# An eight-core decoder step: VectorE's order in the early phase, own-token work moved off GpSimd, packed masks, and later transposes in the forget heads

## The edit

In the early loop VectorE makes the low half of the prefix tile before (`prefix_low(j - 1)`) and of the value weights (`weights_low(j)`) after the scale factor of tile j instead of ahead of it. The sum of squares of the own tokens and their scaling go from GpSimd to VectorE, and TensorE's sum over partitions and ScalarE's root for them go from tile 5 to behind tile 6 and tile 7. The two masks arrive packed (bf16 pairs and bytes in 32-bit words), so that their conversions (one on GpSimd, one on VectorE) fall away. Convolution steps move from two own-forget steps to the value steps. In the forget heads, adaLN transposes and the transposes of the previous head go to the second column half, after two of its eight tiles.

```diff
-CONV_AT.update({t: 4 for kind in ("q", "fo") for t in range(POS[kind, 0, 0] + 2, POS[kind, NJ - 1, 0] + 3)})
+CONV_AT.update({t: 4 for t in range(POS["q", 0, 0] + 2, POS["fo", NJ - 1, 0] + 1)})
 for _t in V_AT:
-    CONV_AT.update({_t - 1: 20, _t: 15})
+    CONV_AT.update({_t - 1: 22, _t: 17})
...
+TURN_AT, TURN_MID = {}, {}
+MID_KT = 2
 for _n, _g in enumerate(ADA_GROUPS):
-    if _n >= NJ + 2:
+    if _g[-1] + 1 in F_AT[1:]:
+        TURN_MID[_g[-1] + 1] = [_n]
+    elif _n >= NJ + 2:
         TURN_AT.setdefault(_g[-1] + 2, []).append(_n)
-OWN_SUM_AT = 5
+XT_AT = 3
@@ TensorE
             def own_sum():
                 pe.wait_ge(const_ready, 1)
                 pe.wait_ge(x_summed, 1)
+                pe.wait_ge(mod_made, NJ)
                 mm(OWN_SUM, ones[:, :], row[:, :], start=True, stop=True).then_inc(own_summed, 1)
@@ f_pre_products
                     for kt in range(NJ):
+                        if i and kt == MID_KT:
+                            for n in TURN_MID.get(b, []):
+                                turn(n)
+                            for name, r, _ in MIDS_AT[b]:
+                                fill(name, r)
                         mm(FV[i][:, 0:PH], w_hi[:, hi, kt, :], hp_hi[:, kt, cols], start=kt == 0, stop=False)
...
-                    if i == 0:
-                        for name, r, _ in MIDS_AT[b]:
-                            fill(name, r)
@@ TensorE, early loop
-                if j == OWN_SUM_AT:
-                    own_sum()
...
                 elif j == NJ - 2:
                     for b in range(NJ, NJ + HH):
                         ada_products(b)
+                    own_sum()
@@ ScalarE, early loop
-                if j == OWN_SUM_AT - 2:
+                if j == XT_AT:
                     wait(xt_loaded, 16)
                     st.tell(A(hsq[:, :, :], xt[:, :, :], ACT.Square), x_squared)
-                if j == OWN_SUM_AT:
-                    wait(const_ready, 2)
-                    wait(own_summed, 1)
-                    st.tell(A(row2[:, :], OWN_SUM, ACT.Sqrt, bias=eps[:, :], scale=1.0 / D), own_root)
+            wait(const_ready, 2)
+            wait(own_summed, 1)
+            st.tell(A(row2[:, :], OWN_SUM, ACT.Sqrt, bias=eps[:, :], scale=1.0 / D), own_root)
@@ VectorE, early loop
             rows_out(0)
-            weights_low(0)
             wait(vec_head, 16)
             for j in range(NJ):
                 modulation(j)
                 st.settle()
                 st.tell(V.tensor_scalar(am[:, j, :], ...), am_made)
+                if j:
+                    prefix_low(j - 1)
+                weights_low(j)
                 if j < NJ - 1:
                     rows_out(j + 1)
-                wait(hp_hi_made, j + 1)
-                st.settle()
-                st.tell(V.scalar_tensor_tensor(hp_lo[:, j, :], xp[:, j, :], am[:, j, 0:1], ...), hp_split)
-                if j < NJ - 1:
-                    weights_low(j + 1)
-                if j == OWN_SUM_AT:
-                    wait(own_root, 1)
-                    st.tell(V.reciprocal(row2[:, :], row2[:, :]), own_inv)
+                if j == XT_AT + 2:
+                    wait(x_squared, 1)
+                    st.do(V.tensor_tensor(hsq[:, 0:4, :], hsq[:, 0:4, :], hsq[:, 4:8, :], ALU.add))
+                    st.settle()
+                    st.do(V.tensor_tensor(hsq[:, 0:2, :], hsq[:, 0:2, :], hsq[:, 2:4, :], ALU.add))
+                    st.settle()
+                    st.tell(V.tensor_tensor(row[:, :], hsq[:, 0, :], hsq[:, 1, :], ALU.add), x_summed)
             rows_out(NJ + HH - 1)
+            prefix_low(NJ - 1)
             modulation(NJ)
-            wait(h_normed, 1)
+            wait(own_root, 1)
+            st.do(V.reciprocal(row2[:, :], row2[:, :]))
+            st.settle()
+            st.do(V.tensor_tensor(h[:, :, 0:NT], xt[:, :, :], over_tiles(row2[:, :], NT), ALU.mult))
@@ VectorE, steps
-                    st.do(V.tensor_copy(masks[:, :, :], masks_wide[:, :, :]))
...
+                for n in TURN_MID.get(t, []):
+                    modulation(n)
                 for name, r, _ in MIDS_AT[t]:
                     fill(name, r)
@@ GpSimd: the three hsq adds, the product h = xt * row2 and the copy pm <- pm_wide are gone
```

More of the change, by code:

```diff
@@ L33 @@
 NY = EXT - HIST
+NPM = NPRE + 1 + HIST + 1
 FF = 2816
@@ L260 @@
 assert 0 < CONV_AT[F_AT[4]] < 30
-TURN_AT = {}
+TURN_AT, TURN_MID = {}, {}
+MID_KT = 2
 for _n, _g in enumerate(ADA_GROUPS):
-    if _n >= NJ + 2:
+    if _g[-1] + 1 in F_AT[1:]:
+        TURN_MID[_g[-1] + 1] = [_n]
+    elif _n >= NJ + 2:
         TURN_AT.setdefault(_g[-1] + 2, []).append(_n)
-OWN_SUM_AT = 5
+XT_AT = 3
 OA_AT = {POS["ga", HH * r + HH - 1, 0] + 2: r for r in range(2)}
@@ L358, in program @@
     assert place[0] - where["q"] >= size([P, NJ, HELD * P])
-    masks_wide = at("masks_wide", [P, LV + 1, P], I32, where["S"])
     att = new("att", [P, HH, P])
@@ L369, in program @@
     rs_pre = new("rs_pre", [P, NPRE])
-    pm = new("pm", [P, NPRE + 1 + HIST], BF16)
+    pm = new("pm", [P, NPM], BF16)
     gate = at("gate", [P, NJ, NO], F32, where["rs_pre"])
@@ L373, in program @@
     fp, dec = new("fp", [P, NPRE]), new("dec", [P, NPRE + 1])
-    pm_wide = at("pm_wide", [P, NPRE + 1 + HIST], F32, where["fp"])
     sum_pre = at("sum_pre", [P, NPRE], F32, where["fp"])
@@ L397, in program @@
     EARLY_V = Z[2:] + FV + M + Z[:1]
-    OWN_SUM = Z[OWN_SUM_AT % 2][:, 0:NT]
+    OWN_SUM = Z[1][:, 0:NT]
     MEAN_PRE = Z[0][:, 0:PT]
@@ L406, in program @@
     wv_hi_made, wv_split, v_last = sem("wv_hi_made"), sem("wv_split"), sem("v_last")
-    vec_head, own_inv, h_normed = sem("vec_head"), sem("own_inv"), sem("h_normed")
+    vec_head = sem("vec_head")
     cv_done, bv_made = sem("cv_done"), sem("bv_made")
@@ L420, in program @@
         sem("const_loaded"), sem("x2_loaded"))
-    pm_made, lb_made = sem("pm_made"), sem("lb_made")
+    lb_made = sem("lb_made")
     ident_loaded, const_ready = sem("ident_loaded"), sem("const_ready")
@@ L578, in _ @@
                     sp.dma_start(hist[:, :, :], hist_in).then_inc(hist_loaded, 16)
-                    sp.wait_ge(pre_root, 1)
-                    sp.dma_start(pm_wide[:, :], pm_in).then_inc(pm_loaded, 16)
+                    sp.dma_start(pm[:, :].bitcast(I32), pm_in).then_inc(pm_loaded, 16)
                 if b == M0 + 11:
-                    sp.dma_start(masks_wide[:, :, :], masks_in).then_inc(const_loaded, 16)
+                    sp.dma_start(masks[:, :, :].bitcast(I32), masks_in).then_inc(const_loaded, 16)
                     sp.dma_start(bmask[:, :], bmask_in).then_inc(const_loaded, 16)
@@ L676, in ada_products @@
                         pe.wait_ge(mod_made, n - 1)
-                        if b == OWN_SUM_AT + 2:
+                        if b == NJ + HH:
                             pe.wait_ge(own_root, 1)
@@ L1173, in taken @@
                         hs = heads(j // HH)
-                        wait(pm_made, 1)
+                        wait(pm_loaded, 16)
                         st.settle()
                         st.tell(V.tensor_tensor(ext[:, hs, 0:HIST], ext[:, hs, 0:HIST],
-                                                pm[:, NPRE + 1:].unsqueeze(1).to_broadcast([P, HH, HIST]), ALU.mult),
+                                                pm[:, NPRE + 1:NPRE + 1 + HIST].unsqueeze(1).to_broadcast([P, HH, HIST]), ALU.mult),
                                 halo_masked)
@@ L1424, in weights_low, with prefix_low @@
                 st.tell(V.tensor_tensor(wv_lo[:, j, :], wv_raw[:, j, :], wv_hi[:, j, :].bitcast(F32), ALU.subtract), wv_split)
+            def prefix_low(j):
+                wait(hp_hi_made, j + 1)
+                st.settle()
+                st.tell(V.scalar_tensor_tensor(hp_lo[:, j, :], xp[:, j, :], am[:, j, 0:1], hp_hi[:, j, :].bitcast(F32),
+                                               ALU.mult, ALU.subtract), hp_split)
             rows_out(0)
-            weights_low(0)
             wait(vec_head, 16)
@@ L1432, in _ @@
                 st.tell(V.tensor_scalar(am[:, j, :], mod[:, SC1 * NJ + j, :], 1.0, col(V_MIX, j), ALU.add, ALU.mult), am_made)
+                if j:
+                    prefix_low(j - 1)
+                weights_low(j)
                 if j < NJ - 1:
                     rows_out(j + 1)
-                wait(hp_hi_made, j + 1)
-                st.settle()
-                st.tell(V.scalar_tensor_tensor(hp_lo[:, j, :], xp[:, j, :], am[:, j, 0:1], hp_hi[:, j, :].bitcast(F32),
-                                               ALU.mult, ALU.subtract), hp_split)
-                if j < NJ - 1:
-                    weights_low(j + 1)
-                if j == OWN_SUM_AT:
-                    wait(own_root, 1)
-                    st.tell(V.reciprocal(row2[:, :], row2[:, :]), own_inv)
+                if j == XT_AT + 2:
[5 more added lines that the diff above has]
+                    st.tell(V.tensor_tensor(row[:, :], hsq[:, 0, :], hsq[:, 1, :], ALU.add), x_summed)
             rows_out(NJ + HH - 1)
```

(26 more changed lines are left out.)

## The computation

```python
def decoder_layer(x, c, s0, buf, ...):
    mod = silu(c) @ w_ada + b_ada
    sh1, sc1, g1, sh2, sc2, g2 = split(mod, 6)
    h = rmsnorm(x, norm_mix_w) * (1.0 + sc1) + sh1
    z = h @ w_in + b_in
    q_raw, f_raw, i_raw, og_raw, glu_a, glu_b, gate_a, gate_b = split(z)
    o_a, s_new = hgrn2_branch(q_raw, f_raw, i_raw, og_raw, lb, hgrn_norm_w, s0)   # f = lb + (1-lb)*sigmoid(f_raw)
    o_b, buf_new = conformer_conv_branch(glu_a, glu_b, buf, ...)                  # 31 taps, depthwise
    merged = concat([sigmoid(gate_a) * o_a, sigmoid(gate_b) * o_b]) @ w_out
    x = x + g1 * merged
    h2 = rmsnorm(x, norm_ffn_w) * (1.0 + sc2) + sh2
    gg, uu = split(h2 @ w_ffn_in)
    return x + g2 * ((silu(gg) * uu) @ w_ffn_out), s_new, buf_new
```

## The kernel as it stood

| what | value |
|---|---|
| time, median of 3 | 576.83 us (575.66 to 577.68) |
| the profiled execution's own time | 574.37 us |
| its span (core 0, the slowest; others from 562.4) | 572.6 us |
| PE busy | 535.6 us (94%) |
| PEld, DVE busy | 503.3 us (88%), 290.0 us (51%) |
| ACT, POOL busy | 127.0 us (22%), 54.7 us (10%) |
| PEclk in 40 slices of 14.3 us | `9998999999979999989999999999999999999999` |
| DMA, mean | 201 GB/s, 115.27 MB |
| chain that ended last | PE 71%, DVE 17%, DMA 5%, ACT 4%, issue 1% |

### Profiler output for the unedited kernel

The page is one execution under the profiler, slowest core; times in us unless marked ns, Lnnn a source line. Parts: engine busy times, 40 slices in busy tenths (PEclk is TensorE's granted clock), DMA queues, the critical chain, the costliest instruction groups (busy, mean ns, idle before and its releaser), DMA issues.

```text
span 572.6 us, 10948 instructions; the slowest of 8 cores (562.4 to 572.6 us)
## 1 busy us (share of the span) xinstructions
PE 535.6 (94%) x4544; PEld 503.3 (88%) x4544; DVE 290.0 (51%) x704; ACT 127.0 (22%) x233; POOL 54.7 (10%) x75
## 2 busy tenths in 40 slices
PE   2996899999979999989989999899999999999996
PEld 1765699999979998879979978899999999999995
DVE  2666324358967674888887776426222511111112
ACT  2343112132300201223232144442210200001000
POOL 0355101000121111200321110000000000000000
PEclk9998999999979999989999999999999999999999
DMA  7992769989980407813444124799999998887001
GB/s 214 327 302 69 213 181 303 334 264 290 114 201 1 148 1 223 297 61 121 148 148 137 59 102 148 224 312 325 326 319 346 332 332 292 276 262 263 1 1 38
DMA packets 36465, 115.27 MB, mean 201 GB/s; under 512 B 6080, under 2 KB 8000, under 8 KB 36416
## 3 DMA queue, kind: packets, MB, share of 16 engines
q1 hardware_dynamic: 36416, 114.57, 64.9%
HBM read 112.72 MB, written 1.84 MB: 200 GB/s over the span
## 4 chain that ended last, share of the span: by engine, by line
PE 71%; DVE 17%; DMA 5%; ACT 4%; issue 1%; SPq 0%; DVEq 0%; ACTq 0%
PE Z L662 43%; DVE y L1237 5%; DMA w_raw<-wall 3%; PE FV L754 3%; PE FV L736 3%; PE FV L756 2%; PE FV L755 2%; PE FV L738 2%; PE FV L737 2%; DVE dec L1373 2%; PE M L790 2%; PE Z L698 2%; PE Z L681 2%; PE M L698 1%; PE M L800 1%
## 5 line engine op out<-in xcount | busy, mean ns | idle before, releaser
L662 PE MATMUL Z<-h,w_raw 128*128 128x132 f32 (+2 forms) x768 | 95.9, 284 | 1.9 <-DVE mod L1126 1.9
L662 PEld LDWEIGHTS Z<-h,w_raw 128*128 128x128 f32 x768 | 94.3, 189 | 2.1 <-issue 2.1
L1237 DVE SCALAR_TENSOR_TENSOR y<-ext,vec,y 128x162 f32<-128x162 f32 x240 | 81.9, 408 | 0.4 <-ACT bvrow L984 0.3
L736 PE MATMUL FV<-hp_hi,w_hi 128*128 128x448 f32 x128 | 49.6, 388 | 0.0
L737 PE MATMUL FV<-hp_lo,w_hi 128*128 128x448 f32 x128 | 47.7, 373 | 0.0
L738 PE MATMUL FV<-hp_hi,w_lo 128*128 128x448 f32 x128 | 47.7, 373 | 0.0
L662 PE MATMUL Z<-h2n,w_raw 128*128 128x132 f32 x384 | 43.5, 276 | 0.0
L662 PEld LDWEIGHTS Z<-h2n,w_raw 128*128 128x128 f32 x384 | 43.4, 190 | 0.0
L681 PE MATMUL Z<-w_raw,crows 128*32 128x128 f32 x768 | 27.9, 284 | 12.2 <-DMA w_raw<-wall 11.7
L681 PEld LDWEIGHTS Z<-w_raw,crows 128*32 128x32 f32 x768 | 20.0, 112 | 18.6 <-issue 11.8
L754 PE MATMUL FV<-w_hi,hp_hi 128*128 128x256 f32 x112 | 33.3, 297 | 3.3 <-DVE w_lo L1108 3.3
(11 more groups left out here) (234 smaller groups left out, 853.7 us busy)
## 6 DMA issues: line engine op xcount, KB each, us to landing
w_raw<-wall SPq DMA_DIRECT2D x147, 512.0 KB, 6.8
w_more<-wall SPq DMA_DIRECT2D x45, 512.0 KB, 10.3
xp<-xp_in SPq DMA_DIRECT2D x8, 448.0 KB, 14.2
wv_raw<-wv_in SPq DMA_DIRECT2D x8, 256.0 KB, 15.2
w_more<-wall SPq DMA_DIRECT2D x4, 384.0 KB, 4.1
w_raw<-wall SPq DMA_DIRECT2D x4, 384.0 KB, 4.6
xt<-xt_in SPq DMA_DIRECT2D x1, 648.0 KB, 12.6
x<-xt_in SPq DMA_DIRECT2D x1, 528.0 KB, 13.1
```

What stands on the lines that cost most here:

```text
L662: last = mm(out, w[:, kt, :], moving(b, kt), start=kt == 0 and kk == 0, stop=kt == nk - 1 and ends_group(b), skip_group_check=True)
L736: mm(FV[i][:, 0:PH], w_hi[:, hi, kt, :], hp_hi[:, kt, cols], start=kt == 0, stop=False)
L1237: st.tell(V.scalar_tensor_tensor(out, x, w, out, ALU.mult, ALU.add), conv_step)
```

## Measured

The kernel now needs 3.6% less time.

The changed kernel takes 555.65 us (553.07 to 557.33, four executions) against 576.25 us: a ratio of 0.9638, 95% interval 0.9593 to 0.9683.

The account below looks back on a forecast made before the run. TensorE was taken to set the end nearly everywhere, so the gain is its removed idle time and slow clock: 9 + 3.5 + 1 + 1.9 = 15.4, less about 1.5, so 14 us; forecast 563 us, range 557 to 570.

Parts of the forecast that it names:

- Early loop, counted at 9 us: Early loop: scale factor made first removes TensorE's stall and the slow clock behind it, first tile starts earlier; 9 of 10.5 us.
- the danger named in the forecast: Early loop and seven heads: GpSimd's square sums hold VectorE up, some 1.5 us lost in twelve places, ending at 580 us.
- Waits newly uncovered, 1.5 us taken off: Deduction from the summed gain of 15.4 us: about 1.5 us for waits that the change newly uncovers.
- Value stage, 3.5 us: Mask conversion (0.6 us) and eight convolution steps leave the path to the low weights; most of 3.3 us wait goes: 3.5 us.
- Forget heads, 1 us: In the heads TensorE does six products ahead of transposes it waited 5.3 us for, but first needs the adaLN row: 1 us.
- The last modulation behind the heads, 1.9 us: Last modulation no longer queues behind a head's scan, which ends a 1.9 us wait.

## Afterwards

### Why the prediction was right in direction and too small

**The main cause.** The early loop gives the largest part. In the kernel before, VectorE made each tile's scale factor behind the low halves of the tile before, and in one tile also behind the reciprocal of the own tokens' root and beside GpSimd's long product: there a 128x2 instruction took 2.55 us instead of 0.23. In the changed kernel the factor comes first and the own tokens' root and product come behind the loop; the tiles run at TensorE's own 5.05 us, and the first own product starts at 69.2 us instead of 77.4 in the mean of eight cores. With the early loop alone put back, the changed kernel loses 11.5 us (ratio 0.9866 instead of 0.9666 to the kernel before); with the forget heads alone put back it loses 6.7 us, with the convolution steps alone 2.5 us. That is 20.7 us together, where the whole change gave 19.2 us beside them (0.0334 of 575.6); each of these is known to some 3 us.

Which part of the early loop's change does it is only half shown. Of the 7 us too many in three tiles (core 0), 5.0 lie in the one tile that held the root, the reciprocal and GpSimd's product (10.1 us long), 1.7 in the tile beside GpSimd's sums of squares and 0.3 in the tile between; two earlier tiles, at 26.1 and 31.1 us, came 5.07 us apart in the old order too. With the own tokens' sums and product given back to GpSimd, but behind the loop and with the factor first, most of the gain stayed: the next tile took 5.03 us. The order and the later place of the own tokens' work were not parted from each other.

**Early loop, counted at 9 us: about right.** The forecast was that three tiles would shrink from 22.2 to 15.2 us, with 2.5 us of slow clock behind them, and that one more microsecond would come from an earlier start. Measured: 15.16 us, the start moved from 13.5 to 12.8 us in the mean, and the first own product came 8.2 us earlier (9.0 us between the changed kernel and the one with the early loop put back). The slow clock behind the stall cost 2.8 us in the mean of the cores before; the changed kernel has 1.5 us of it, in another place, told next. VectorE's adds (2.7 us) and product (1.5 us) were 4.2 us instead of some 3, and TensorE never waited for them. That GpSimd's sums would fall on the scale factor and hold it up, the danger named in the forecast, did happen now and then (the instruction before the factor took 0.89 us instead of 0.16 ahead of tile 2), but TensorE did not wait for a factor in any of the eight tiles.

**Waits newly uncovered, 1.5 us taken off: the waits were not new.** The forecast expected the loads of the last adaLN blocks to move along as TensorE gets earlier, and they did: TensorE reached these blocks about 10 us earlier, and waited for their loads 1.4 to 2.5 us on five cores, 1.2 us in the mean of eight. In the kernel before it had waited 0.6 to 1.9 us on seven cores, also 1.2 us in the mean. Two lines show it, of core 0 before (60 to 75 us) and of core 2 after (50 to 75 us):

```profile
PE Z L681 <- DMA w_raw<-wall: 1.9, 2, 1.3
```

```profile
PE Z L682 <- DMA w_raw<-wall: 1.7, 1, 1.7
```

What is new is slow clock behind a single wait. On the slowest core of the changed kernel the wait of 1.67 us was followed by a granted clock of 0.62 and 0.52 in the next two stretches of 6 us, mostly the lower level of 1.2 GHz instead of 2.4, and its first own product started at 73.3 us; one other core had the same, a third a third of it, which makes the 1.5 us in the mean. The three cores that did not wait started theirs at 65.5 to 66.4 us. With half of these loads left out, seven of eight cores had no wait, and the clock stayed at 1.00 on that core. The time is that of the slowest core, so some of the early gain is still unused.

**Value stage, 3.5 us: right in size, one of its two reasons wrong.** It shrank by 2.5 us ahead of the value products and 1.5 us in them. With the convolution steps put back but the masks still packed, the wait for the low weights was 3.2 us, against 3.3 before the change and 0.8 after it: the conversion of the masks had next to no part in it.

**Forget heads, 1 us: this is the step that failed.** The sum said that six products ahead of the transposes would save little, because TensorE must then wait for the adaLN row instead. Measured, the heads shrank by 4.2 us in the mean of the cores (134.0 to 129.8), and by 2.4 us between the kernel with the heads put back and the changed one beside it (133.2 to 130.8; below, the second pair). Three things stand in place of the 1 us:

- The waits. Those for fp, the head's forget gate, which TensorE transposes, 4.4 us in the mean (5.3 us on core 0, three times, up to 2.2 us each), are gone, and 2.2 us for the adaLN row came: 2.2 us less, and 1.2 us less in the second pair (3.9 to 2.7). The exchange that was forecast is there, and unevenly: 1.5 us on core 0 of the changed kernel, 4.5 us on its core 2.
- A wait that the sum did not name. In the last head TensorE waited 1.2 us for a row of the layer norm, on every core before the change and again with the heads put back, and on none after it.
- The clock behind the waits, which the sum left out here although it counted it in the early loop and in the value stage: 1.1 us in the mean, on four of eight cores, and 3.4 us on the slowest. In the second pair it was 0.9 against 0.6 us, so this part is not shown to be the main one.

The waits of cores 0 and 2 of the changed kernel over the heads:

```profile
PE Z L692 <- DVE arow L1118: 1.5, 3, 0.8
```

```profile
PE Z L692 <- DVE arow L1118: 4.5, 4, 1.8
```

In the kernel before, the products right after a wait of 2.07 us show the clock (timeline, core 0; the same products of the gate took 0.37 us elsewhere), and so do three of the windows over its heads (PE busy, PEclk, DMA share, GB/s), some 3.5 us lost (16 x 0.03 + 16 x 0.08 + 16 x 0.11):

```profile
297.01 0.63 PE L786 MATMUL M<-ident,fp 128*128 128x128 f32 x4 [2.07 <-DVE fp L1375]
...
298.90 0.72 PE L736 MATMUL FV<-hp_hi,w_hi 128*128 128x448 f32 x1
```

```profile
232.00:248.00 16.00, 13.82 (x115) 0.97 0.68 228
248.00:264.00 16.00, 16.00 (x128) 0.92 0.38 130
...
296.00:312.00 16.00, 14.99 (x124) 0.89 0.24 72
```

The five cores whose longest wait there was 2.1 to 2.2 us took 133.4 to 137.1 us for the heads; the three whose longest was 1.2 us took 131.1 to 131.9. Since the slowest core sets the time, it is the first group that counts.

**The last modulation behind the heads, 1.9 us: the wait right, the clock left out again.** The stage behind the heads shrank by 2.2 us in both pairs. The wait of 1.9 us for the modulation is gone on every core. Behind it, on four of the eight cores, the next 32 products had taken 5.35 us instead of 3.68, at a granted clock of 0.68: 0.8 us in the mean. Another 0.3 us are adaLN transposes that now stand in the last head. A new wait of 0.9 us, for gate, takes part of it back. Cores 4 and 0 of the kernel before:

```profile
364.83 5.51 PE L662 MATMUL Z<-h,w_raw 128*128 128x132 f32 x32 [1.90 <-DVE mod L1126]
```

```profile
367.36 3.85 PE L662 MATMUL Z<-h,w_raw 128*128 128x132 f32 x32 [1.90 <-DVE mod L1126]
```

So the two terms, 2.9 us in the sum, are worth 6.4 us between the kernels before and after, 4.6 us by the stages when the heads alone are put back, and 6.7 us by the time, known to some 3 us. Which of the two moves, of the adaLN transposes or of the head's own, does more was not tried.

**The account of the whole.** In the mean of the cores the gain is 18.6 us against the forecast 14: 8.2 us in the early phase, where 9 less 1.5 were counted, 4.0 instead of 3.5 in the value stage, 4.2 instead of 1 in the heads and 2.2 instead of 1.9 behind them. The largest miss is that of the heads. The measured times differ by 20.6 us; the last 2 us lie in which core and which execution is the slowest, and no run explains them. They are more than the 1.4 us by which the time missed the range.

The Trainium skill, "TensorE: Matmul & The Clock Gate", section "HAM oscillation — how this bites in real kernels", describes waits for loads between bursts of products that send the clock down, so that more is paid than the wait. The windows of the early phase agree in kind, with 12 us at 0.62 and 0.52 behind a wait; but the waits in that section's example are of some 3 to 5 us, and here one of 1.67 us was enough on one core, so the measurement decides. The Trainium skill, "SBUF — State Buffer", section "Who interferes with whom", has GpSimd and some VectorE instructions exclude each other for a whole instruction; the 128x2 instruction that took 2.55 us beside GpSimd's product of 2.70 us agrees.

### What to carry to other kernels

When a stage's work is moved, list every wait of TensorE in it, on every core, small ones too: here one of 1.2 us that stood on all cores was left out. Price a wait by the wait and by the clock that may fall behind it: look at which cores have a single long wait, because the slowest core is likely to be one of them. In a software pipeline, put the small instruction that other engines wait for ahead of the long ones that only the same tile needs; slack made so also absorbed a blocked VectorE here. And when a stage gets 10 us shorter, look for the loads that were issued just in time: they set the end for some cores and not for others.

### What the runs showed of the hardware that was not expected

- After a wait of 1.67 us the granted clock fell and stayed down for most of 12 us on one core of the changed kernel. Other cores waited about as long without such a fall: in another execution core 2 waited 1.66 us at the same place and kept 1.00, and core 6 beside the first waited 1.97 us and kept 1.00. A shorter wait did it elsewhere: two of 1.13 and 0.84 us on core 4 went with 1.7 us of slow clock. So the clock behind one wait of this length costs between nothing and some 5 us (6 x 0.38 + 6 x 0.48), and eight cores spread by 9 us (65.5 to 74.3) at the first own product.
- VectorE's copy of `arow` out of TensorE's accumulator took 0.28 to 0.29 us with GpSimd's sum running or not, in all 64 cases of the changed kernel, while `am` (0.23 us) took up to 2.55 us beside GpSimd: of the two small instructions only the one that reads SBUF was held up.
